# The first block's top-256 search moved into the attention and shared out over GpSimd, ScalarE and VectorE

## The chip, the cores and the metric

The kernel runs on the 8 cores of one Trainium2 chip. Each core does its own share of one layer step and the cores do not wait for each other in the stretch that is changed. The metric is the device time of the slowest core in microseconds (us). Three runs of the kernel before took 802.75, 803.66 and 856.7 us, the median is 803.66.

## The reference, cut to what matters

One layer of a streaming encoder: RMSNorm, one combined input projection, two groups of attention heads, an output projection, a feed-forward part. The change lies in the sparse group. For each query an indexer scores all admissible keys, and only the 256 best keys (topk is 256 here) are attended to:

```python
rel = jax.nn.relu(jnp.einsum('bqhd,bsd->bqhs', iqb, ik).astype(jnp.float32))
score = jnp.einsum('bqh,bqhs->bqs', iwb.astype(jnp.float32) * w_scale, rel)
adm = (qp[:, None] // CHUNK) >= k_chunk[None, :]
score = jnp.where(adm[None], score, -jnp.inf)
top_val, top_idx = lax.top_k(score, topk)
valid = jnp.isfinite(top_val)
...
s = jnp.einsum('bqjgd,bqnjd->bqjgn', qg, kg).astype(jnp.float32) * (dh ** -0.5)
```

The dense group (8 heads of latent attention) sweeps over all admissible keys with a plain softmax.

## The kernel before, in words

**Rows and blocks.** Each core owns two blocks of 128 query rows. Block 0 sees 1024 keys, block 1 sees 2048. The whole run is a chain of stages: projection of all rows (`project`, up to about 262 us of the span), attention (`attend_prompt`, about 262 to 548 us), output projection and feed-forward.

**The search.** For 128 queries at once the 256th largest score is found bit by bit. One step compares all scores with a trial bound `cand`, counts the hits into `cnt` (L88 for the sign, L93 for each of 31 bits, one VectorE instruction over 128x1024 or 128x2048 that both compares and counts), and sets the next bound with two instructions on one column (L89/L90, L94/L96, L98 for the last bit). After these 32 rounds come the choice steps: keys above the bound (L101), keys equal to it (L105), a running count of these (L108), the first of them that are still needed (L111), and a join of both sets (L1860). Each round needs the bound of the round ahead of it.

**Where the search stands before.** Block 0's scores are made inside the projection. Twelve of its steps run there on VectorE, three in each of the items 13 to 16 (an item is one tile of rows). The other 24 and the join run on VectorE in the first 16 fills of the attention. Block 1's search follows on VectorE, spread by weights (`SEARCH_WEIGHTS`) over the remaining fills, the slots and the first sparse slots.

**Fills.** The attention begins with 40 fills of matmul banks (`uses`, u = 0 to 39), which expand the latent rows: L fills (u = 0, 1, 8, 9, 18, 19, 28, 29) turn latent rows, K fills (2 to 5, 12 to 15, 22 to 25, 32 to 35) make keys, V fills (the rest) make values. TensorE fills (L52 to L54, L1593), ScalarE copies out (L1687 for L, twice L1690 for K, once L1694 for V), VectorE takes the low half of an L fill (L1846). With each of the first 16 fills go two index units of block 1: TensorE makes 128x512 products (L1526, L1527), ScalarE applies the relu (L1677), and an index add weights it and adds it to the score. Of the 32 adds 24 are VectorE's (L1834, L1839) and 8, every fourth, GpSimd's in two instructions (L1759, L1764). A relu waits for the add two units back, since there are two buffers.

**Slots.** Then come 32 slots, one head of one block each: dense block 0 (slots 0 to 7), dense block 1 (8 to 15), and 16 sparse ones. In the loop's turn s TensorE makes the scores of slot s+1 (L1547, for block 1 in two halves a and b), turns the probabilities of slot s (L1557) and adds values (L1572). VectorE takes the masked minimum of slot s+1 (L1819, a and b for block 1) with search steps between. ScalarE copies the turned probabilities of slot s (L1670), then takes the exponentials of slot s+1 (L1662), for block 1 both after minimum b. In slots 1 to 4 the sparse keys are turned as well (L1620, L1699, L1851). Sparse slots of block 0 need the chosen set of block 0, which SyncE spreads by DMA (`spread_rows(0)`, L1491, L1493); those of block 1 need that of block 1.

**Order.** Every engine runs its own list in program order; semaphores order the lists. An instruction that waits holds up all that is behind it on its engine.

## Time and profile before

| what | value |
|---|---|
| median of three runs | 803.66 us |
| the profiled execution, its own time | 805.11 us |
| its span, first to last instruction (core 6, the slowest) | 803.3 us |
| spans of the eight cores | 791.9 to 803.3 us |
| busy share of the span: TensorE, VectorE, ScalarE, GpSimd | 88, 62, 48, 34 % |
| projection / fills 0 to 15 / fills 16 to 39 | to 262 / 262 to 328 / 328 to 362 us |
| dense slots of block 0 / of block 1 / sparse slots | 362 to 404 / 404 to 472 / 472 to 548 us |

A row of the trace gives the start, the duration, the engine, the line, what is written from what is read, and in brackets the idle time of the engine just before with the instruction that ended it. The profiled execution stands 1.45 us above the median, so a sum made against it is lowered by that much to stand beside the median.

### The profile page before, as it was taken

The numbers are of one execution on the slowest core, as the hardware profiler recorded it, in microseconds if no ns is written. First come the engines' busy times: TensorE is split into PE (matmuls) and PEld (weight loads), VectorE is DVE, ScalarE is ACT, GpSimd is POOL, SyncE is SP. The second block draws the span as 40 slices with busy tenths as digits, with TensorE's granted clock in tenths as the row PEclk, the third lists the DMA queues.
The fourth block names the chain that finished last, engine by engine and source line by source line (L and its number), as shares of the span: only waits on it lengthen the run. The fifth ranks groups of instructions, "written<-read, shape, count | busy, mean of one in ns | idle before, by whom it ended". The sixth has DMA issues, their size and how long they took to land. (4 is left out here: it accounts for less than half of the span.)

```text
span 803.3 us, 12664 instructions; the slowest of 8 cores (791.9 to 803.3 us)
## 1 busy us (share of the span) xinstructions
PE 707.4 (88%) x4731; PEld 631.7 (79%) x4731; DVE 494.8 (62%) x922; ACT 386.7 (48%) x666; POOL 272.0 (34%) x327
## 2 busy tenths in 40 slices
PE   4879999998766777788899999996989999999994
PEld 4879998776755544665677788996989999999994
DVE  4544542367787899878869995333265666667332
ACT  5754435364454545454635456664154444444442
POOL 0144255262284223300200002850044556556550
PEclk9989999798988889999989999999899999999997
DMA  8868445833631810006000005102428566656731
GB/s 256 257 208 232 146 117 166 229 121 105 180 110 47 187 41 2 1 2 117 20 1 1 1 13 192 40 1 81 131 61 228 158 175 186 164 139 180 203 110 54
DMA packets 116117, 93.66 MB, mean 117 GB/s; under 512 B 22444, under 2 KB 105332, under 8 KB 115320
## 3 DMA queue, kind: packets, MB, share of 16 engines
q1 hardware_dynamic: 116056, 92.85, 41.4%
q8 instruction: 38, 0.62, 0.3%
q14 instruction: 23, 0.19, 0.1%
HBM read 81.82 MB, written 8.00 MB: 112 GB/s over the span
## 5 line engine op out<-in xcount | busy, mean ns | idle before, releaser
L1944 POOL TENSOR_TENSOR fw_w_lo<-fh_stage,fw_w_hi 128x1024 fp32r<-128x1024 f32 (+1 forms) x38 | 111.0, 2922 | 113.4 <-ACT fw_w_hi L1937 113.4
L52 PE MATMUL ff_bank<-fh_h_hi,fw_w_hi 128*128 128x260 f32 x352 | 100.0, 284 | 0.8 <-PEq L77 0.8
L54 PE MATMUL ff_bank<-fh_h_hi,fw_w_lo 128*128 128x260 f32 x352 | 100.1, 284 | 0.0
L53 PE MATMUL ff_bank<-fh_h_lo,fw_w_hi 128*128 128x260 f32 x352 | 99.9, 284 | 0.0
L52 PE MATMUL pj_zp<-pj_wk_hi,pj_xt_hi 128*128 128x304 f32 x256 | 84.9, 331 | 12.8 <-DVE pj_wk_lo L1249 10.3
L1670 ACT ACTIVATE pre_probt<-at_p_t 128x512 f32<-128x512 f32 x88 | 48.3, 595 | 74.0 <-PE at_p_t L1557 73.4
L53 PE MATMUL pj_zp<-pj_wk_lo,pj_xt_hi 128*128 128x304 f32 x256 | 81.7, 319 | 0.0
L54 PE MATMUL pj_zp<-pj_wk_hi,pj_xt_lo 128*128 128x304 f32 x256 | 81.4, 318 | 0.0
L1937 ACT ACTIVATE fw_w_hi<-fh_stage 128x2048 fp32r<-128x2048 f32 (+1 forms) x38 | 63.9, 1684 | 28.0 <-PE ff_bank L54 19.2
L1944 DVE TENSOR_TENSOR fw_w_lo<-fh_stage,fw_w_hi 128x1024 fp32r<-128x1024 f32 (+1 forms) x38 | 45.5, 1200 | 47.9 <-ACT fw_w_hi L1937 47.9
L815 POOL TENSOR_TENSOR pj_xt_lo<-pj_xt,pj_xt_hi 128x1024 fp32r<-128x1024 f32 x15 | 36.4, 2429 | 107.5 <-ACT pj_xt_hi L845 83.0
L93 DVE TENSOR_SCALAR_CACHE_REDUCE at_rel<-at_score,pre_bits 128x2048 bf16<-128x2048 f32 x31 | 72.6, 2342 | 0.2
L52 PEld LDWEIGHTS ff_bank<-fh_h_hi,fw_w_hi 128*128 128x128 f32 x352 | 66.9, 190 | 1.6 <-issue 1.2
L54 PEld LDWEIGHTS ff_bank<-fh_h_hi,fw_w_lo 128*128 128x128 f32 x352 | 66.9, 190 | 0.0
L53 PEld LDWEIGHTS ff_bank<-fh_h_lo,fw_w_hi 128*128 128x128 f32 x352 | 66.8, 190 | 0.0
L52 PEld LDWEIGHTS pj_zp<-pj_wk_hi,pj_xt_hi 128*128 128x128 f32 x256 | 52.7, 206 | 15.6 <-issue 13.4
L1572 PEld LDWEIGHTS at_p_o<-at_VA,pre_probt 128*128 128x128 f32 x384 | 47.8, 198 | 9.6 <-issue 8.7
L1662 ACT ACTIVATE at_prob<-at_prob,at_st 128x1024 f32<-128x1024 f32 (+1 forms) x48 | 49.9, 1072 | 7.7 <-DVE at_st L1819 7.7
L53 PEld LDWEIGHTS pj_zp<-pj_wk_lo,pj_xt_hi 128*128 128x128 f32 x256 | 52.8, 206 | 0.8
L54 PEld LDWEIGHTS pj_zp<-pj_wk_hi,pj_xt_lo 128*128 128x128 f32 x256 | 52.2, 204 | 0.0
L52 PE MATMUL ff_bank<-fw_a_hi,fw_w_hi 128*128 128x260 f32 x176 | 50.6, 288 | 0.7 <-issue 0.3
L1547 PE MATMUL at_p_s<-at_KA,pre_qa 96*128 96x512 f32 x96 | 47.4, 621 | 2.9 <-DMA pre_qa<-scr_qa 2.2
(347 smaller groups left out, 1821.6 us busy)
## 6 DMA issues: line engine op xcount, KB each, us to landing
fh_stage<-in_w_gate SPq DMA_DIRECT2D x22, 512.0 KB, 4.6
fh_stage<-in_w_up SPq DMA_DIRECT2D x22, 512.0 KB, 5.9
fh_stage<-in_w_down SPq DMA_DIRECT2D x16, 704.0 KB, 5.3
pj_xt<-in_xT SPq DMA_DIRECT2D x17, 512.0 KB, 4.8
pj_x<-in_x SPq DMA_DIRECT2D x17, 512.0 KB, 4.0
pq_w<-in_w_q SPq DMA_DIRECT2D x11, 512.0 KB, 6.2
wo_raw<-in_w_o SPq DMA_DIRECT2D x8, 512.0 KB, 5.2
out_p_latent<-pj_zk SPq DMA_DIRECT2D x16, 128.0 KB, 1.7
```

The lines of the kernel that those rows point to most:

```text
L52: pe.matmul(out, lhs[0], rhs[0], start=start, stop=False)
L53: pe.matmul(out, lhs[0], rhs[1], start=False, stop=False)
L54: return pe.matmul(out, lhs[1], rhs[0], start=False, stop=stop)
L93: step(dve.tensor_scalar(hit, score, thr, 0.0, ALU.is_ge, ALU.add, cnt))
L815: pool.tensor_tensor(xt_lo[n % 2][:, :, :], xt[n % 2][:, :, :], xt_hi[n % 2][:, :, :].bitcast(F32), ALU.subtract).then_inc(s_lo_pool, 1)
L1547: mm = pe.matmul(to, qa[:, h, :], KA[:, h, a:a + 512], start=True, stop=True)
L1572: mm = pe.matmul(to, probt[t_turn.at(n, f) % 2][:, b, :], vals, start=blk == 0, stop=blk == t.W // P - 1)
L1662: act.activation(to, to, ACT.Exp, bias=negm[:, slot_no[n, h]:slot_no[n, h] + 1], scale=-1.0).then_inc(t_exp.sem, 1)
L1670: act.activation(probt[a][:, :, :], p_t[a][:, :], ACT.Copy).then_inc(t_pt.sem, 1)
L1937: act.activation(self.w_hi[u % DEPTH][:, 0:w], self.stage[u % DEPTH][:, 0:w], ACT.Copy).then_inc(self.s_whi, 1)
L1944: eng.tensor_tensor(self.w_lo[a][:, at], self.stage[a][:, at], self.w_hi[a][:, at].bitcast(F32), ALU.subtract).then_inc(self.s_wlo[half], 1)
```

## The change

The 12 search steps leave the projection. In the attention the 32 rounds of block 0 are split in three: GpSimd marks the hits (a compare of 128x1024 scores with the bound, written as bf16), ScalarE sums the marks with a copy that accumulates, and VectorE sets the next bound (`next_bound`, two instructions on one column). `per_fill` says where: one round in every odd fill (20), one in each of the slots 0 to 7 (8), two in each of the slots 8 and 9 (4), each round at the end of its fill or slot on ScalarE and VectorE. The four choice steps and the join of block 0 come on VectorE in slots 10 to 13. All 32 index adds are VectorE's. Block 1's search is placed by new weights: 12 of its steps in the fills (9 before), and none after the dense slots. `spread_rows(0)` on SyncE's queue goes behind the load of block 1's queries, and each block has a column pair of its own for bound and count. The core of the diff:

```diff
+def next_bound(dve, step, i, cand, miss, cnt):
+    if i == 0:
+        step(dve.tensor_scalar(miss.bitcast(mybir.dt.int32), cnt, TOPK - 0.5, -1.0, ALU.is_lt, ALU.mult))
+        return dve.tensor_scalar(cand, miss, 1 << 30, None, ALU.bitwise_xor)
+    k = 31 - i
+    step(dve.tensor_scalar(miss, cnt, TOPK - 0.5, float(1 << k), ALU.is_lt, ALU.mult))
+    if k:
+        return dve.tensor_scalar(cand, cand, miss, 1 << (k - 1), ALU.bitwise_xor, ALU.bitwise_xor)
+    return dve.tensor_tensor(cand, cand, miss, ALU.bitwise_xor)
...
-                for n in searched(i):
-                    steps[n][1]()
...
-    by_dve = [q % late.U < late.U - 1 for q in index]
-    MASK_SLOT = [1, 20]
+    per_fill = [u % 2 for u in range(len(uses))] + [1] * 8 + [2] * 2 + [0] * (len(slots) - 10)
+    MASK_SLOT = [14, 18]
+    CHOICE_SLOT = 10
-    SEARCH_WEIGHTS = [0] * (INDEX_FILLS + 1) + [0.8] * (len(uses) - INDEX_FILLS - 1) + [2.3] * 8 + [4.8] * 8 + [1] * 4
+    SEARCH_WEIGHTS = [0] * (INDEX_FILLS + 1) + [1.2] * (len(uses) - INDEX_FILLS - 1) + [2.3] * 8 + [4.8] * 8
...
-            spread_rows(0)
             t_fill.wait(sp, 0, segs[0].H * segs[0].C)
             sp.dma_start(qa, scr["qa"][:, :, 1 * P:2 * P]).then_inc(in_qa, 16)
+            spread_rows(0)
...
+            def count_hits(i):
+                act.wait_ge(s_hit, i + 1)
+                act.activation(hit[0], hit[0], ACT.Copy, accum_out=pre["search"][0][2]).then_inc(s_counted, 1)
...
+                for i in COUNTS_AT[u]:
+                    count_hits(i)
...
+                for i in COUNTS_AT[len(uses) + s]:
+                    count_hits(i)
...
+            for i in range(COUNTS):
+                if i:
+                    pool.wait_ge(s_bound, i)
+                bound = pre["search"][0][0].bitcast(F32) if i else 0.0
+                pool.tensor_scalar(hit[0], score[0][:, :], bound, None, ALU.is_ge).then_inc(s_hit, 1)
...
+            def set_bound(i):
+                cand, miss, cnt, _ = pre["search"][0]
+                dve.wait_ge(s_counted, i + 1)
+                next_bound(dve, step, i, cand, miss, cnt).then_inc(s_bound, 1)
...
-                for do in share(early[BEFORE_WEIGHTS:], u, INDEX_FILLS):
-                    do()
                 for k in index_after(u):
-                    if by_dve[k]:
-                        add(k)
+                    add(k)
+                for i in COUNTS_AT[u]:
+                    set_bound(i)
...
+                for i in COUNTS_AT[len(uses) + s]:
+                    set_bound(i)
```

VectorE in the projection, at the end of the search for the sample rows (the 32 new frames, tiles `pj_sample_...`), before:

```order
L364 TENSOR_TENSOR pj_sample_su<-pj_sample_su 32x1
L88 TENSOR_SCALAR pj_hit,pre_found<-pre_score 128x1024
L89 TENSOR_SCALAR pre_bits<-pre_found 128x1
L90 TENSOR_SCALAR pre_bits<-pre_bits 128x1
L93 TENSOR_SCALAR pj_hit,pre_found<-pre_score,pre_bits 128x1024
L94 TENSOR_SCALAR pre_bits<-pre_found 128x1
L96 TENSOR_SCALAR pre_bits<-pre_bits 128x1
L93 TENSOR_SCALAR pj_hit,pre_found<-pre_score,pre_bits 128x1024
L94 TENSOR_SCALAR pre_bits<-pre_found 128x1
L96 TENSOR_SCALAR pre_bits<-pre_bits 128x1
L408 TENSOR_SCALAR pj_sample_chosen,pj_sample_st<-pj_sample_score,pj_sample_su 32x544
```

and of the change, at the same place (the lines of the changed file are 13 higher here):

```order
L377 TENSOR_TENSOR pj_sample_su<-pj_sample_su 32x1
L421 TENSOR_SCALAR pj_sample_chosen,pj_sample_st<-pj_sample_score,pj_sample_su 32x544
L422 TENSOR_SCALAR pj_sample_st<-pj_sample_st 32x1
L423 TENSOR_SCALAR pj_sample_hit<-pj_sample_score,pj_sample_su 32x544
L424 SCALAR_TENSOR_TENSOR pj_sample_score<-pj_sample_hit 32x544
```

The three steps that stood between the sample's last bound and its choice are gone; at the three later places of three steps it is the same.

VectorE in the first fills of the attention (`at_rel` holds a relu's result, `at_score` block 1's scores, `pre_score` block 0's), before:

```order
L1846 TENSOR_TENSOR lt_lo<-at_p_s,lt_hi 128x512
L93 TENSOR_SCALAR at_chosen,pre_found<-pre_score,pre_bits 128x1024
L94 TENSOR_SCALAR pre_bits<-pre_found 128x1
L96 TENSOR_SCALAR pre_bits<-pre_bits 128x1
L1834 TENSOR_SCALAR at_score<-at_rel,at_iws 128x512 x2
L1846 TENSOR_TENSOR lt_lo<-at_p_s,lt_hi 128x512
L93 TENSOR_SCALAR at_chosen,pre_found<-pre_score,pre_bits 128x1024
L94 TENSOR_SCALAR pre_bits<-pre_found 128x1
L96 TENSOR_SCALAR pre_bits<-pre_bits 128x1
```

and of the change:

```order
L1830 TENSOR_TENSOR lt_lo<-at_p_s,lt_hi 128x512
L1818 TENSOR_SCALAR at_score<-at_rel,at_iws 128x512 x2
L1830 TENSOR_TENSOR lt_lo<-at_p_s,lt_hi 128x512
L1823 SCALAR_TENSOR_TENSOR at_score<-at_rel,at_iws,at_mask 128x512 x2
L84 TENSOR_SCALAR pre_bits<-pre_found 128x1
L85 TENSOR_SCALAR pre_bits<-pre_bits 128x1
L1823 SCALAR_TENSOR_TENSOR at_score<-at_rel,at_iws,at_score 128x512 x4
L87 TENSOR_SCALAR pre_bits<-pre_found 128x1
L89 TENSOR_SCALAR pre_bits<-pre_bits 128x1
```

The 128x1024 comparisons are gone from VectorE's list; four adds stand between one bound (L84/L85, L87/L89) and the next.

VectorE in the dense slots of block 1 (L1819 is the minimum, with `at_zero` the half a, with `at_mask` the half b), one turn of the loop before:

```order
L1819 ISA at_prob,at_st<-at_p_s,at_zero 128x1024
L1819 ISA at_st 128x1
L93 TENSOR_SCALAR at_rel,pre_found<-at_score,pre_bits 128x2048
L94 TENSOR_SCALAR pre_bits<-pre_found 128x1
L96 TENSOR_SCALAR pre_bits<-pre_bits 128x1
L1819 ISA at_prob,at_st<-at_p_s,at_mask,at_st 128x1024
L1819 ISA at_st 128x1
L93 TENSOR_SCALAR at_rel,pre_found<-at_score,pre_bits 128x2048
L94 TENSOR_SCALAR pre_bits<-pre_found 128x1
L96 TENSOR_SCALAR pre_bits<-pre_bits 128x1
```

and of the change the turn of slot 8, from behind minimum a to its end (L106 is the comparison of block 1's search here, L1803 the minimum):

```order
L106 TENSOR_SCALAR at_rel,pre_found<-at_score,pre_bits 128x2048
L107 TENSOR_SCALAR pre_bits<-pre_found 128x1
L109 TENSOR_SCALAR pre_bits<-pre_bits 128x1
L1803 ISA at_prob,at_st<-at_p_s,at_mask,at_st 128x1024
L1803 ISA at_st 128x1
L106 TENSOR_SCALAR at_rel,pre_found<-at_score,pre_bits 128x2048
L107 TENSOR_SCALAR pre_bits<-pre_found 128x1
L109 TENSOR_SCALAR pre_bits<-pre_bits 128x1
L87 TENSOR_SCALAR pre_bits<-pre_found 128x1
L89 TENSOR_SCALAR pre_bits<-pre_bits 128x1
L87 TENSOR_SCALAR pre_bits<-pre_found 128x1
L89 TENSOR_SCALAR pre_bits<-pre_bits 128x1
```

Two bounds of block 0 (L87/L89) now end the turn, ahead of the next turn's minimum a.

## Rows read from the trace of the kernel before

**Rows 1.** Windows: stretch, its length, each engine's busy us, clock granted, DMA

```profile
262.00:328.00 66.00, 48.99 (x184) 33.78 (x184) 61.63 (x117) 34.33 (x62) 21.60 (x21) 0.92 0.31 70
404.00:472.00 68.00, 68.00 (x423) 53.10 (x422) 62.62 (x97) 32.01 (x47) 0.00 (x0) 0.96 0.00 1
```

**Rows 2.** Timeline of the projection: the sample's choice and what waits for it

```profile
226.38 1.22 DVE L88 TENSOR_SCALAR_CACHE_REDUCE pj_hit<-pre_score 128x1024 bf16<-128x1024 f32 x1
...
231.54 0.77 DVE L408 TENSOR_SCALAR_CACHE_REDUCE pj_sample_chosen<-pj_sample_score,pj_sample_su 32x544 bf16<-32x544 f32 x1
...
236.71 0.75 ACT L304 ACTIVATE pj_sample_prob<-pj_sample_prob,pj_sample_st 32x544 f32<-32x544 f32 x1 [4.50 <-DVE pj_sample_st L355]
...
237.60 0.68 PE L206 MATMUL pj_pb<-pre_ident,pj_sample_prob 32*128 32x32 f32 x5 [7.24 <-ACT pj_sample_prob L304]
```

**Rows 3.** Timeline of the projection's last instructions and the attention's first on TensorE

```profile
258.50 0.43 SPq L643 DMA_DIRECT2D out_p_ik<-pj_zk  x1
...
260.12 0.68 DVE L1155 TENSOR_TENSOR pre_KI<-pj_kbank,pre_KI 64x512 fp32r<-64x512 f32 x1
...
262.23 1.09 PE L1593 MATMUL at_p_s<-pre_ident,lt_rows 128*128 128x128 f32 x4 [5.68 <-PEq L77]
```

**Rows 4.** VectorE's groups by line, 262 to 328 us: count, busy us, mean ns

```profile
L93 DVE TENSOR_SCALAR_CACHE_REDUCE at_chosen<-pre_score,pre_bits 128x1024 bf16<-128x1024 f32 x20 | 25.5, 1275 | 0.2
L1839 DVE SCALAR_TENSOR_TENSOR at_score<-at_rel,at_iws,at_score 128x512 f32<-128x512 f32 x21 | 17.1, 841 | 0.5
...
L108 DVE TENSOR_TENSOR_SCAN pre_score<-at_chosen 128x1024 f32<-128x1024 bf16 x1 | 2.3, 2292 | 0.0
```

**Rows 5.** ScalarE, timeline: two relus, then the two copies of a K fill

```profile
272.17 0.60 ACT L1677 ACTIVATE at_rel<-at_p_i 128x512 f32<-128x512 f32 x1 [1.29 <-DVE at_score L1839]
272.67 0.59 ACT L1677 ACTIVATE at_rel<-at_p_o 128x512 f32<-128x512 f32 x1
...
273.14 1.21 ACT L1690 ACTIVATE at_KA<-at_p_s 64x512 f32<-64x512 f32 x2
```

**Rows 6.** ScalarE, timeline of the projection: a 128x1024 activation that accumulates

```profile
228.68 1.04 ACT L853 ACTIVATE pj_x<-pj_x 128x1024 f32<-128x1024 f32 x1
```

**Rows 7.** GpSimd's groups by line and shape, whole span

```profile
L1786 POOL TENSOR_TENSOR wo_lo<-wo_raw,wo_hi 128x1024 fp32r<-128x1024 f32 x8 | 19.0, 2374 | 0.6
...
L1784 POOL CAST wo_hi<-wo_raw 128x1024 fp32r<-128x1024 f32 x8 | 8.3, 1036 | 12.5 <-DMA wo_raw<-in_w_o 12.5
```

**Rows 8.** TensorE, timeline: the first matmul of two V fills in a row

```profile
355.25 0.39 PE L52 MATMUL at_p_s<-at_KB,lu_hi 128*128 128x512 f32 x1
...
356.61 0.39 PE L52 MATMUL at_p_s<-at_KB,lu_hi 128*128 128x512 f32 x1
```

**Rows 9.** VectorE, timeline: two steps of block 1's search in a row

```profile
352.15 2.35 DVE L93 TENSOR_SCALAR_CACHE_REDUCE at_rel<-at_score,pre_bits 128x2048 bf16<-128x2048 f32 x1
...
354.98 2.35 DVE L93 TENSOR_SCALAR_CACHE_REDUCE at_rel<-at_score,pre_bits 128x2048 bf16<-128x2048 f32 x1
```

**Rows 10.** Timeline of the slots: first minimum, block 1's first and last, exponentials

```profile
362.33 1.22 DVE L1819 CUSTOM_DVE_ANT_0 at_prob<-at_p_s,pre_mask 128x1024 f32<-128x1024 f32 x1 [4.56 <-PE at_p_s L1547]
...
403.68 1.22 DVE L1819 CUSTOM_DVE_ANT_0 at_prob<-at_p_s,at_zero 128x1024 f32<-128x1024 f32 x1 [4.22 <-PE at_p_s L1547]
...
410.91 1.28 DVE L1819 CUSTOM_DVE_ANT_0 at_prob<-at_p_s,at_mask,at_st 128x1024 f32<-128x1024 f32 x1 [3.30 <-PE at_p_s L1547]
...
412.24 2.19 ACT L1662 ACTIVATE at_prob<-at_prob,at_st 128x1024 f32<-128x1024 f32 x2 [3.09 <-DVE at_st L1819]
...
412.64 1.22 DVE L1819 CUSTOM_DVE_ANT_0 at_prob<-at_p_s,at_zero 128x1024 f32<-128x1024 f32 x1 [0.44 <-PE at_p_s L1547]
...
470.24 1.28 DVE L1819 CUSTOM_DVE_ANT_0 at_prob<-at_p_s,at_mask,at_st 128x1024 f32<-128x1024 f32 x1
```

**Rows 11.** An index add beside GpSimd's, timeline

```profile
301.22 1.28 POOL L1764 TENSOR_TENSOR at_score<-at_rel,at_score 128x512 f32<-128x512 f32 x1
...
301.60 1.45 DVE L1839 SCALAR_TENSOR_TENSOR at_score<-at_rel,at_iws,at_score 128x512 f32<-128x512 f32 x1
```

More of the change, by code:

```diff
@@ L523, in project @@
         s_zst = pre["z_stored"]
-        KI, KR, score, chosen, mask = (pre[x] for x in ("KI", "KR", "score", "chosen", "mask"))
-        cand, miss, cnt, need = pre["search"]
+        KI, KR, score, mask = (pre[x] for x in ("KI", "KR", "score", "mask"))
         in_own, in_qconst, in_wqb = m.sem("own_in"), m.sem("q_const_in"), m.sem("w_q_b_in")
@@ L1385, in attend_prompt @@
     index = list(range(HI * late.U))
-    by_dve = [q % late.U < late.U - 1 for q in index]
     INDEX_FILLS = len(index) // 2
-    added = [sum(x == by_dve[k] for x in by_dve[:k + 1]) for k in index]
-    MASK_SLOT = [1, 20]
+    per_fill = [u % 2 for u in range(len(uses))] + [1] * 8 + [2] * 2 + [0] * (len(slots) - 10)
+    COUNTS = 32
+    COUNTS_AT = [list(range(COUNTS))[sum(per_fill[:u]):sum(per_fill[:u + 1])] for u in range(len(per_fill))]
+    MASK_SLOT = [14, 18]
     KB_SLOTS = range(1, 5)
-    BEFORE_WEIGHTS = 0
-    SEARCH_WEIGHTS = [0] * (INDEX_FILLS + 1) + [0.8] * (len(uses) - INDEX_FILLS - 1) + [2.3] * 8 + [4.8] * 8 + [1] * 4
+    CHOICE_SLOT = 10
+    SEARCH_WEIGHTS = [0] * (INDEX_FILLS + 1) + [1.2] * (len(uses) - INDEX_FILLS - 1) + [2.3] * 8 + [4.8] * 8
     SEARCH_WEIGHTS += [0] * (len(uses) + len(slots) - len(SEARCH_WEIGHTS))
@@ L1750, in spread @@
                 pool.tensor_tensor(at, at, mask[n][:, :], ALU.add).then_inc(s_mask, 1)
-            def add(q):
-                h, u = divmod(q, late.U)
-                a, w = late.units[u]
-                pool.wait_ge(s_relu, q + 1)
-                r, to = rel[q % 2], score[1][:, a:a + w]
-                weight = iws[:, h:h + 1].broadcast_to([P, w])
-                pool.tensor_tensor(r, r, weight, ALU.mult).then_inc(s_wtd, 1)
-                pool.wait_ge(s_wtd, added[q])
-                if h:
-                    is_added(pool, q - late.U)
-                base = to if h else mask[1][:, a - (late.W - 1024):a - (late.W - 1024) + w]
-                pool.tensor_tensor(to, r, base, ALU.add).then_inc(s_add[False], 1)
             pool.memset(zero[:, :], 0.0).then_inc(s_zero, 1)
@@ L1770, in _ @@
             pool.memset(VB[:, :, :, DH:DH + 1], 1.0).then_inc(s_ones, 1)
-            pool.wait_ge(s_iw, 1)
-            pool.wait_ge(boot["mask_narrow"], 1)
-            for k in index:
-                if not by_dve[k]:
-                    add(k)
+            for i in range(COUNTS):
[3 more added lines that the diff above has]
+                pool.tensor_scalar(hit[0], score[0][:, :], bound, None, ALU.is_ge).then_inc(s_hit, 1)
             for s in range(len(slots)):
@@ L1861, in join @@
                     dve.wait_ge(s_choice, n + 1)
-                steps = search_steps(dve, step, scored, score[n][:, :], hit[n], chosen[n][:, :], cand, miss, cnt, need)
-                return steps[0 if n else EARLY_STEPS:] + [(1.06 * blocks[n].W, join)]
+                steps = search_steps(dve, step, scored, score[n][:, :], hit[n], chosen[n][:, :], *pre["search"][n])
+                return steps[0 if n else 32:] + [(1.06 * blocks[n].W, join)]
             plans = [search(n) for n in range(OWN)]
-            early = [do for _, do in plans[0]]
-            for do in early[:BEFORE_WEIGHTS]:
-                do()
+            choice = [found] + [do for _, do in plans[0]]
             dve.wait_ge(s_zero, 1)
@@ L2307, in build @@
                "y_stored": m.sem("y_stored"), "o_sample": m.sb("o_sample", [P, KD, MINE])}
-        bits, found = m.sb("bits", [P, 2], U32), m.sb("found", [P, 2])
-        pre["search"] = bits[:, 0:1], bits[:, 1:2], found[:, 0:1], found[:, 1:2]
+        bits, found = m.sb("bits", [P, OWN, 2], U32), m.sb("found", [P, OWN, 2])
+        pre["search"] = [(bits[:, n, 0:1], bits[:, n, 1:2], found[:, n, 0:1], found[:, n, 1:2]) for n in range(OWN)]
         with ExitStack() as early:
```

41 lines of the change are left out of this document (13 added, 28 removed).

## The prediction, made before the changed kernel ran

> **What bounds the kernel now.** The windows by stage come first. In the first 16 fills VectorE is busy 61.63 of 66 us and TensorE 48.99: VectorE sets the pace there [rows 1]. In the dense slots of block 1 it is the other way round: TensorE is busy 68.00 of 68 us, VectorE 62.62 [rows 1]. So work taken from VectorE pays in the fills, and work given to it in those slots has little room. The timeline of the projection shows where the early search steps stand: three steps run from 226.38 to 231.54, ahead of the sample rows' choice; ScalarE's exponential waits 4.50 us for the end of that choice, and TensorE then waits 7.24 us for the exponential [rows 2]. The groups by line give VectorE's prices in the first fills: 20 comparisons of 1275 ns against 21 adds of 841 ns on the mean [rows 4]. The first minimum comes at 362.33, so the fills take 100.1 us from TensorE's start at 262.23 [rows 3, 10]. The slots of block 0 last from there to 403.68, and the eight turns from slot 7 to the last minimum b from 403.68 to 470.24, 66.56 us [rows 10].
>
> **Projection.** Without the three steps (5.16 us) the choice starts that much earlier, and ScalarE can gain no more than the 4.50 us that it waited: -4.5. At the end the last instruction of VectorE ends at 260.80, that of SyncE's queue at 258.93 [rows 3]. VectorE's three last steps go, SyncE's end stays, so the attention starts 1.9 us earlier: -1.9. The bounds of both together are -1.9 (if TensorE meets something else after the wait) and -7.1.
>
> **Prices of a round.** GpSimd's mark does not occur in this trace. Its nearest rows are a cast of 128x1024 at 1036 ns and an operation on two tensors of the same size at 2374 ns [rows 7]. The mark reads one tensor, like the cast, so it is nearer to that row, and compares on top: I take 1.2 us, with 1.04 and 2.37 as bounds. ScalarE's sum is priced as the accumulating activation of 128x1024, 1.04 us [rows 6]. The two small instructions of the next bound are what lies between a comparison of 2.35 us and the next one's start, 2.83 - 2.35 = 0.48 us, of which some 0.04 is the readout: 0.44 [rows 9]. Three hand-overs at an estimated 0.1 us come on top (ScalarE started 0.05 us after VectorE's minimum ended at 412.19 in [rows 10]). One round is then 1.2 + 1.04 + 0.44 + 0.3 = 3.0 us.
>
> **Fills 0 to 15.** VectorE keeps 32 adds at 0.84 and 8 bounds at 0.44, 30.4 us, and stops being the bound. ScalarE takes its place: for a pair of K fills four copies at 0.60, four relus at 0.50 and a sum of 1.04, 5.4 us [rows 5, 6]; there are four such pairs, 21.8 us. For the four pairs of V and L fills TensorE is the slower: a V fill is six matmuls in 1.36 us, and the four index units of a pair are eight more, 2 x 1.36 + 8 x 0.227 = 4.5 us [rows 8], 18.1 us in all; I price L pairs alike. That is 40 us, and I add 3.5 for the start and for two engines that take turns as the bound: 43.5 against 66. A round of 3.0 us fits into a pair, so the mark costs nothing here. -22.5; if ScalarE's and TensorE's parts add up rather than overlap, each V and L pair costs some 2 us more, -14.
>
> **Fills 16 to 39.** Here VectorE was not full; now it has twelve steps of block 1 at 2.83 us [rows 9], twelve bounds at 0.44 and four low halves at about 0.68 (priced as the subtraction of [rows 3]): 34.0 + 5.3 + 2.7 = 42 us. The rounds run beside the steps: a step and a bound take 3.27 us, a round 3.0. A mark up to 1.5 us stays covered. With 2 us for K pairs (four copies and a sum are 3.4 us on ScalarE) it is 44 us against 34.3 before (328 to 362.33): +9.7. Both parts of the fills together: -12.8.
>
> **Slots 0 to 7.** Each turn gets a bound on VectorE and a sum on ScalarE behind its exponential; a step of block 1 covers the wait. Eight bounds are 3.5 us, of which the turns that TensorE paces hide some: +2.
>
> **Slots 7 to 14, where the change gives back.** The bound stands at the end of VectorE's turn, behind ScalarE's sum, which stands behind the exponentials, which wait for minimum b. From the start of minimum b that is 1.33 to the exponentials, 2.19 for them, 1.04 for the sum, 0.1 and 0.44: 5.1 us [rows 6, 10]. Queued behind the waiting bound is the next turn's minimum a, and TensorE, ScalarE and all later slots wait for that. Turn 7: minimum b came 7.23 us after minimum a, paced by TensorE [rows 10], so the turn is 7.23 + 5.1 = 12.3 us, where it was 8.96. Turn 8: minimum a 1.22 and one step 2.83, then 5.1, then a second whole round of 3.0, which nothing covers: 12.2. Turn 9 has one step more: 15.0. Turn 10 has two minima and two steps, 8.2. Turns 11 to 13 carry block 0's choice: above and equal (about 1.6 each, a comparison and what goes with it), scan 2.29, first and join (about 1.3 each, as a comparison) [rows 4], while turn 13 has one step and block 1's first choice of about 2.5 instead of two steps: 11.4, 10.5 and 10.5. Turn 14 is 3.6 up to minimum b. The sum is 83.7 against 66.56: +17.1.
>
> **Afterwards.** By its last minimum b TensorE has less left over from the turn before, and VectorE has no scan, first and join in the first sparse slots: -1.
>
> **Covered edits.** The eight adds taken from GpSimd are in the fills' sum. `spread_rows(0)` now waits for the join in turn 13; the turn of slot 15 needs it about 14 us later by the turns above; if its transfers took longer than that, the sparse slots would start late by what is missing. The mask work on GpSimd stands behind the last mark and long before its use.
>
> **Sum.** 805.11 - 4.5 - 1.9 - 12.8 + 2 + 17.1 - 1 = 804.0. The profiled execution was 1.45 above the median, so 802.6 beside the median of 803.66: I forecast 802.5, no measurable difference.
>
> **Rivals.** *The waits of turns 7 to 9 do not bind* (TensorE has work in stock and catches up): then the turns are what VectorE works, 8.96, 9.1 and 11.9 instead of 39.5 us, -9.6, which gives 793. For it speaks that TensorE was the one without idle time; against it that minimum a of the next turn stands behind the bound. *The other side: a slow mark.* At 2.37 us a round is 4.2 us, 0.9 above what covers it, in twelve rounds 10.8, and 1.17 in each of the turns 8 and 9: +13, 815.5. From a mark of about 1.55 us the kernel is slower than before. For it speaks that GpSimd's operation on two tensors takes 2374 ns; against it the cast [rows 7]. By the Trainium skill (GPSIMD Engine Reference, 4.1 Engine selection) elementwise work belongs on VectorE, with GpSimd about twice as slow for two inputs and roughly at line rate for one. By that rule this mark stays near 1.2 and the sum stands; no row before shows a compare on GpSimd. *The lists get in each other's way in the first fills*: ScalarE's sum stands ahead of the next fill's copies, and if mark, sum and copies run one after the other, a pair takes some 1.3 us more: eight pairs, +10.5, 813. *The mark and the adds shut each other out*: an add beside GpSimd's add took 1.45 us where the mean is 0.84 [rows 11]. If all eight marks of the first fills held up adds for their whole 1.2 us, +9.6, 812. Against it: after a bound ScalarE has copies of 1.2 us and a relu to do before the next add, and the mark is over by then. The Trainium skill (SBUF — State Buffer, Who interferes with whom) says that a VectorE instruction with two SBUF inputs and a GpSimd instruction that reads SBUF lock each other out in whole; the row above, stretched by 0.61 us, agrees with some such lock.
>
> **Chances and range.** The forecast (797 to 809) 0.48, no binding waits 0.15, slow mark 0.15, lists in each other's way 0.15, lock 0.07. Two per cent, 16 us, is about what a measurement of this kernel can tell from no change. Faster than 787.6 needs the first rival and more from the fills: 0.09. Slower than 819.7 needs the slow mark or the crossed lists and more: 0.10. Within: 0.81. The range 789.5 to 815.5 leaves out about 0.2, the outer halves of these cases.
>
> **What the profile would show.** Right: ScalarE's exponential of the sample some 4.5 us earlier; the attention's start about 6.4 us earlier; the first minimum about 87 us behind it; GpSimd's marks near 1.2 us; in turns 7 to 9 VectorE idle behind ScalarE's sums, and 84 us from block 1's first minimum to its last. Wrong: marks over 1.5 us with ScalarE waiting for them in the fills, or turns 8 and 9 near 9 us, or fills that still last 100 us.

## The result, and the profile after

The changed kernel took 828.82 us (median of four runs, 827.63 to 828.91) against 803.57 before: a ratio of 1.0314, with an interval of 1.0294 to 1.0335. It is slower by 25 us, where no measurable difference was forecast. The 803.57 counts a fourth run beside the three named above; one of the four, 856.7, was a slow run of the kind that every kernel here shows now and then, and the ratio leaves it out.

The head of the page of the kernel after (busy us of each engine, share of the span, instructions); the shares before are in the table ahead of the change:

```profile
span 827.0 us, 12696 instructions; the slowest of 8 cores (815.5 to 827.0 us)
PE 716.4 (87%) x4731; PEld 639.5 (77%) x4731; DVE 462.5 (56%) x866; ACT 419.6 (51%) x730; POOL 342.3 (41%) x343
```

VectorE lost 32 us of work, GpSimd gained 70, and the span grew by 24: work went from the shorter list into a longer way around. The stages tell where. Each figure of the table is the median over the eight cores of one profiled execution. The borders are the attention's first matmul, block 1's first comparison of 128x2048, the first minimum, block 1's first minimum a, its last minimum b and the last minimum of the sparse slots. The last stage, called the rest, ends with the core's last instruction. In the last line the granted clocks of fills 16 to 39, slots 0 to 7 and turns 7 to 14 stand as before → after.

| stage | before | after | change | forecast |
|---|---|---|---|---|
| start of the attention | 262.25 | 259.45 | −2.8 | −6.4 |
| fills 0 to 15 | 65.68 | 47.60 | −18.1 | −22.5 |
| fills 16 to 39 | 33.62 | 52.08 | +18.5 | +9.7 |
| slots 0 to 7 | 38.72 | 48.30 | +9.6 | +2 |
| turns 7 to 14 | 63.62 | 80.66 | +17.0 | +17.1 |
| sparse slots | 71.91 | 72.72 | +0.8 | −1 |
| rest | 260.19 | 260.47 | +0.3 | 0 |
| sum | | | +25.3 | −1.1 |
| clocks | .925, 1.00, 1.00 | .795, .83, .89 | | |

The windows of the kernel after on core 3, at these borders (columns as in [rows 1], to which they answer):

```profile
265.05:312.71 47.66, 43.34 (x184) 32.59 (x184) 29.48 (x54) 41.03 (x77) 26.06 (x13) 0.96 0.44 97
312.71:364.79 52.08, 32.55 (x109) 23.83 (x110) 38.16 (x76) 29.02 (x53) 31.26 (x11) 0.80 0.20 36
364.79:413.11 48.32, 41.77 (x212) 30.54 (x210) 36.10 (x67) 31.02 (x48) 19.89 (x7) 0.83 0.07 14
413.11:493.77 80.66, 71.16 (x395) 53.64 (x394) 65.54 (x104) 36.35 (x54) 22.02 (x9) 0.89 0.02 4
```

and of the kernel before, same core, the same second and third stage:

```profile
324.38:358.57 34.19, 28.10 (x109) 21.80 (x110) 26.16 (x40) 16.57 (x28) 2.50 (x2) 0.90 0.04 7
358.57:397.29 38.72, 33.12 (x204) 24.00 (x203) 33.82 (x53) 22.55 (x33) 4.21 (x2) 1.00 0.33 66
```

In fills 0 to 15 VectorE is busy 29.48 us of 47.66 and no longer the bound. In fills 16 to 39 no engine is full: TensorE 32.55, VectorE 38.16, GpSimd 31.26 of 52.08. Such a stage waits on a loop that passes from engine to engine: mark, sum, bound, next mark. In the slots TensorE's busy time rises from 33.12 to 41.77 us for about the same matmuls, at a granted clock of 0.83 where it was 1.00.

The loop itself, in the timeline of fills 16 to 39 after (core 3; start, duration, engine, line, what is written from what is read, idle time and what ended it):

```profile
317.44 2.84 POOL L1759 TENSOR_SCALAR at_chosen<-pre_score,pre_bits 128x1024 bf16<-128x1024 f32 x1 [1.71 <-DVE pre_bits L89]
...
320.32 1.06 ACT L1709 ACTIVATE at_chosen<-at_chosen 128x1024 bf16<-128x1024 bf16 x1 [2.43 <-POOL at_chosen L1759]
...
321.57 0.15 DVE L87 TENSOR_SCALAR pre_bits<-pre_found 128x1 uint32<-128x1 f32 x1 [1.52 <-ACT at_chosen L1709]
...
322.07 2.84 POOL L1759 TENSOR_SCALAR at_chosen<-pre_score,pre_bits 128x1024 bf16<-128x1024 f32 x1 [1.78 <-DVE pre_bits L89]
```

From mark to mark one round takes 4.63 us, of which the mark is 2.84. ScalarE waits 2.43 us for it, and VectorE 1.52 us for ScalarE, after its own step of block 1 is done. GpSimd's groups by line and shape, whole span, which answer to [rows 7]:

```profile
L1759 POOL TENSOR_SCALAR at_chosen<-pre_score,pre_bits 128x1024 bf16<-128x1024 f32 x31 | 88.1, 2841 | 93.7 <-DVE pre_bits L89 90.4 <-DVE pre_bits L85 3.2
...
L1768 POOL CAST wo_hi<-wo_raw 128x1024 fp32r<-128x1024 f32 x8 | 8.3, 1036 | 17.4 <-DMA wo_raw<-in_w_o 17.4
```

### The profile page after: what moved, and what is told of

It is laid out like the page before. It is cut to its first block and busy times, and to the rows that moved or that the text cites. A ratio compares the mean times of both kernels' runs of the same rounds, so it can differ in the third digit from the quotient of the medians.

```text
span 827.0 us, 12696 instructions; the slowest of 8 cores (815.5 to 827.0 us)
## 1 busy us (share of the span) xinstructions
PE 716.4 (87%) x4731; PEld 639.5 (77%) x4731; DVE 462.5 (56%) x866; ACT 419.6 (51%) x730; POOL 342.3 (41%) x343
## 5 line engine op out<-in xcount | busy, mean ns | idle before, releaser
L1759 POOL TENSOR_SCALAR at_chosen<-pre_score,pre_bits 128x1024 bf16<-128x1024 f32 x31 | 88.1, 2841 | 93.7 <-DVE pre_bits L89 90.4
L106 DVE TENSOR_SCALAR_CACHE_REDUCE at_rel<-at_score,pre_bits 128x2048 bf16<-128x2048 f32 x31 | 72.6, 2341 | 0.1
L1934 DVE TENSOR_TENSOR fw_w_lo<-fh_stage,fw_w_hi 128x1024 fp32r<-128x1024 f32 (+1 forms) x38 | 45.3, 1193 | 48.9 <-ACT fw_w_hi L1927 48.9
L1562 PEld LDWEIGHTS at_p_o<-at_VA,pre_probt 128*128 128x128 f32 x384 | 51.3, 211 | 19.4 <-ACT pre_probt L1660 11.8
L52 PEld LDWEIGHTS pj_zp<-pj_wk_hi,pj_xt_hi 128*128 128x128 f32 x256 | 52.3, 204 | 15.4 <-issue 13.5
L1537 PE MATMUL at_p_s<-at_KA,pre_qa 96*128 96x512 f32 x96 | 53.6, 691 | 8.7 <-ACT at_VA L1684 7.3
L1562 PE MATMUL at_p_o<-at_VA,pre_probt 128*128 128x65 f32 x384 | 51.3, 292 | 8.7 <-ACT pre_probt L1660 8.7
```

The lines of the kernel that those rows point to most:

```text
L52: pe.matmul(out, lhs[0], rhs[0], start=start, stop=False)
L106: step(dve.tensor_scalar(hit, score, thr, 0.0, ALU.is_ge, ALU.add, cnt))
L1537: mm = pe.matmul(to, qa[:, h, :], KA[:, h, a:a + 512], start=True, stop=True)
L1562: mm = pe.matmul(to, probt[t_turn.at(n, f) % 2][:, b, :], vals, start=blk == 0, stop=blk == t.W // P - 1)
L1759: pool.tensor_scalar(hit[0], score[0][:, :], bound, None, ALU.is_ge).then_inc(s_hit, 1)
L1934: eng.tensor_tensor(self.w_lo[a][:, at], self.stage[a][:, at], self.w_hi[a][:, at].bitcast(F32), ALU.subtract).then_inc(self.s_wlo[half], 1)
```

## The experiments

On the chip of the first four experiments the part behind the sparse slots lasted 16 us longer than in the other profiles (its clock 0.84 where it is 0.96), so a kernel is compared with the kernel before on its own chip, and stages are compared within the attention. There the chips agree where two runs have the same stage: fills 16 to 39 take 52.08 us in the kernel after and 52.07 in the run with 28 rounds, slots 0 to 7 48.30 and 48.18.

### What the mark costs

The mark of every round but the first becomes a cast of the same size:

```diff
-                pool.tensor_scalar(hit[0], score[0][:, :], bound, None, ALU.is_ge).then_inc(s_hit, 1)
+                if i:
+                    pool.tensor_copy(hit[0], score[0][:, :]).then_inc(s_hit, 1)
+                else:
+                    pool.tensor_scalar(hit[0], score[0][:, :], bound, None, ALU.is_ge).then_inc(s_hit, 1)
```

> The changed kernel, but from the second round on GpSimd's mark (2.84 us in the trace after) is a plain cast of the same 128x1024 scores to bf16, and every other bound takes the opposite comparison so that the bound stays a finite number; the first block's chosen keys are therefore left out of the computation. All waits, sums and places stay. Theory 'price of the mark': a round is mark + 1.8 us, so with a cast of about 1.04 us (the row on which I had priced it) the fills fall from 99.7 to about 87 us, slots 0 to 7 from 48.3 to about 41, the turns of block 1 from 80.7 to about 77, and the time from 828.8 to about 804. Rival 'the lists wait for each other whatever the mark costs': fills stay near 98 and the time stays above 818.

Measured: 828.3 us against 821.61, ratio 1.012 (1.0054 to 1.0187). The times in the expectation, 804 and 818, were for the other chip, so the stages decide. GpSimd's groups, 250 to 480 us:

```profile
L1760 POOL CAST at_chosen<-pre_score 128x1024 bf16<-128x1024 f32 x31 | 32.2, 1040 | 135.2 <-DVE pre_bits L89 131.2 <-DVE pre_bits L85 4.0
...
L1745 POOL TENSOR_SCALAR pre_chosen<-pre_chosen 128x1024 bf16<-128x1024 bf16 x1 | 1.0, 1043 | 29.9 <-DVE pre_chosen L1854 29.9
```

From the attention's first matmul to the last sparse minimum the kernel after takes 301.4 us, this one 281.9 and the kernel before 273.6 (sums of the stages). So the mark's price, 2.84 against 1.04, is 19.5 us of the 27.8 that the attention lost (18.3 if the whole stretch is taken core by core). With it gone the fills together last 88.0 us, for which the prediction had 87.5 (43.5 and 44), and the turns 77.0, both as expected; the slots keep 45.3, where 41 was expected. A rest of some 8 us stays: with the mark at the price of a cast the kernel is still 1.2 % slower than before, which on 803.6 would be about 813 us (an estimate), inside the forecast's range.

Next, five forms of the mark in turn, by `i % 5`:

```diff
...
+                if form == 1:
+                    mk = pool.tensor_scalar(h0, s0, bound, None, ALU.max)
+                if form == 2:
+                    mk = pool.tensor_scalar(h0.bitcast(F32), s0[:, 0:512], bound, None, ALU.is_ge)
+                if form == 3:
+                    mk = pool.tensor_copy(h0, s0)
+                if form == 4:
+                    mk = pool.tensor_scalar(h0[:, 0:512], s0[:, 0:512], bound, None, ALU.is_ge)
```

> One look for prices: the changed kernel with five forms of the mark in turn (round number modulo 5): the compare of 128x1024 f32 to bf16 as it is; the same with a maximum in place of the compare; a compare of 128x512 f32 to f32; a cast of 128x1024 f32 to bf16; the compare of 128x512 f32 to bf16. Which keys the first block chooses is left out of the computation. If the compare itself is what costs, the maximum is near 1.2 us and both half compares near 1.4. If it is the conversion to bf16, the maximum and the cast are near 2.8 as well and the f32 half is near 0.7. If it is the form with a bound per row (a pointer), the maximum is near 2.8 and the cast near 1.04.

Measured: 838.42 us in the profiled run against 821.61. GpSimd's groups, 250 to 480 us (L1761 compares, L1763 takes the maximum, L1765 and L1769 compare half the columns, L1767 is the cast):

```profile
L1763 POOL TENSOR_SCALAR at_chosen<-pre_score,pre_bits 128x1024 bf16<-128x1024 f32 x7 | 19.9, 2844 | 26.0 <-DVE pre_bits L89 22.0 <-DVE pre_bits L85 4.0
L1761 POOL TENSOR_SCALAR at_chosen<-pre_score,pre_bits 128x1024 bf16<-128x1024 f32 x6 | 17.1, 2846 | 19.3 <-DVE pre_bits L89 19.3
L1765 POOL TENSOR_SCALAR at_chosen<-pre_score,pre_bits 128x512 f32<-128x512 f32 x6 | 9.4, 1567 | 13.8 <-DVE pre_bits L89 13.8
L1769 POOL TENSOR_SCALAR at_chosen<-pre_score,pre_bits 128x512 bf16<-128x512 f32 x6 | 9.4, 1562 | 22.4 <-DVE pre_bits L89 22.4
L1767 POOL CAST at_chosen<-pre_score 128x1024 bf16<-128x1024 f32 x6 | 6.2, 1036 | 29.7 <-DVE pre_bits L89 29.7
```

The maximum costs what the compare costs, and an f32 result what a bf16 one does, so neither the comparison nor the bf16 output is the cause: what is left is the form with a scalar operand on f32 columns. From the two sizes, (2846 − 1562) / 512 is 2.5 ns a column, with about 0.28 us fixed. The first mark, whose bound is a constant, took 2.78, so reading the bound from memory is not it either. On bf16 columns the same form is cheap: the group L1745 in the experiment ahead took 1043 ns for 128x1024 bf16 from bf16 (one instruction, with two constants).

### Where the rounds stand

No rounds in slots 8 and 9:

```diff
-    per_fill = [u % 2 for u in range(len(uses))] + [1] * 8 + [2] * 2 + [0] * (len(slots) - 10)
-    COUNTS = 32
+    per_fill = [u % 2 for u in range(len(uses))] + [1] * 8 + [0] * 2 + [0] * (len(slots) - 10)
+    COUNTS = 28
```

> The changed kernel without its last four rounds, so that the slots 8 and 9 carry none (four bits of the first block's bound are left out of the computation). Theory: turns 8 and 9 lose the wait for sums and second round, 12.2 + 15.0 + 2 x 1.6 as forecast with the real mark against 8.7 + 11: the turns of block 1 fall from 80.7 to about 69 us, all other stages stay, the time is about 817. Rival: TensorE, not the waiting bound, paces these turns: they stay above 77 and the time above 825.

Measured: 836.75 us in one run against 821.61, turns 7 to 14 at 70.29 where they were 80.66 and 69 was expected. The four rounds in slots 8 and 9 cost 10.4 us; the time of 836.75 does not speak for the rival, since it comes from the slower chip. Their timeline after (core 3), turn 8 from minimum b to the next minimum a:

```profile
425.94 1.28 DVE L1803 CUSTOM_DVE_ANT_0 at_prob<-at_p_s,at_mask,at_st 128x1024 f32<-128x1024 f32 x1
427.27 2.19 ACT L1652 ACTIVATE at_prob<-at_prob,at_st 128x1024 f32<-128x1024 f32 x2 [1.27 <-DVE at_st L1803]
429.36 1.04 ACT L1709 ACTIVATE at_chosen<-at_chosen 128x1024 bf16<-128x1024 bf16 x1
430.60 0.15 DVE L87 TENSOR_SCALAR pre_bits<-pre_found 128x1 uint32<-128x1 f32 x1 [0.66 <-ACT at_chosen L1709]
431.10 2.84 POOL L1759 TENSOR_SCALAR at_chosen<-pre_score,pre_bits 128x1024 bf16<-128x1024 f32 x1 [6.10 <-DVE pre_bits L89]
433.97 1.06 ACT L1709 ACTIVATE at_chosen<-at_chosen 128x1024 bf16<-128x1024 bf16 x1 [3.48 <-POOL at_chosen L1759]
435.15 0.15 DVE L87 TENSOR_SCALAR pre_bits<-pre_found 128x1 uint32<-128x1 f32 x1 [4.15 <-ACT at_chosen L1709]
435.48 1.21 DVE L1803 CUSTOM_DVE_ANT_0 at_prob<-at_p_s,at_zero 128x1024 f32<-128x1024 f32 x1
435.66 3.67 PE L1562 MATMUL at_p_o<-at_VA,pre_probt 128*128 128x65 f32 x16 [4.30 <-ACT pre_probt L1660]
```

This is what the prediction described: sum behind exponentials, bound behind sum, a second whole round that VectorE waits out (4.15 us idle), minimum a behind it, and TensorE, which had no idle time in this stage before [rows 1], idle 4.30 us.

Rounds in the fills only:

```diff
+    per_fill = [u % 2 for u in range(len(uses))] + [0] * 8 + [0] * 2 + [0] * (len(slots) - 10)
+    COUNTS = 20
```

> The changed kernel with rounds in the fills alone, 20 of 32 (twelve bits are left out of the computation). It prices slots 0 to 7: if the eight rounds there cost what the trace shows, 48.3 us become about 39, as before, and with turns 8 and 9 as in the run with 28 rounds the time is about 806. If slots 0 to 7 are slow for another reason (the lower clock carried over from the fills), they stay above 44 and the time above 811.

Measured: 828.38 us in one run against 821.61; slots 0 to 7 at 42.43, between the two expectations. With no round in them they are still 3.7 us longer than before, at a clock of 0.89. The cores of this run show what that is. From the first minimum to block 1's first minimum a, core 0 and core 4 (columns as in [rows 1]):

```profile
361.12:403.59 42.47, 37.54 (x204) 27.20 (x202) 33.81 (x53) 23.53 (x34) 4.14 (x2) 0.89 0.07 16
364.19:403.61 39.42, 33.90 (x204) 24.18 (x203) 33.82 (x54) 23.42 (x34) 4.20 (x2) 0.98 0.11 23
```

The lists are the same, the clock is not. Cores 4 and 7, at 0.98, take 39.4 and 39.5 us, close to the 38.7 before; the other six, at 0.89 or 0.90, take 42.2 to 43.0. So some 3 of the 3.7 us are the clock. On core 0 it stands at the lower level (0.50 of full speed) for the first 2.5 us, which comes over from the fills, where TensorE waited and the clock was 0.79; and again from 373.4 to 380.2, after 9.8 us in which TensorE was busy 7.8. On core 4 TensorE was busy 8.6 of 10.5 us at that place and the clock stayed up; what parts the two is not shown.

The eight rounds of the slots add 5.9 (48.30 less 42.43), again with a lower clock, 0.83.

The 28 rounds again, with the bound of a turn moved from its end to behind the next minimum a:

```diff
                     minimum(*nxt, 0)
+                for i in (COUNTS_AT[len(uses) + s - 1] if s else []):
+                    set_bound(i)
...
-                for i in COUNTS_AT[len(uses) + s]:
-                    set_bound(i)
```

> The changed kernel with 28 rounds (four bits of the first block's bound are left out of the computation, as in the run with 28 rounds) and the bound of a slot set behind the next turn's first minimum. It prices the place of the bound in the changed kernel, with the mark's price unchanged: slots 0 to 7 from 48.2 to about 43 us if the waiting bound is what costs there, and 47 or more if the mark's 2.84 us does, since the loop of mark, sum and bound (4.6 us) is longer than a slot of 4.3 us in either place.

Measured: 813.77 us in one run against 800.98; slots 0 to 7 at 43.02 instead of 48.18, marks still 2844 ns. So 5.2 us hang on the place of one waiting instruction, at the mark's full price. Part of that is the clock, 0.89 here for 0.83; the two cores that stand at 0.98 here take 39.6 and 39.9 us, so rounds with a late bound cost little by themselves. The price of the mark counts as well while the bound is early: the cast gave back 3.1 us of the slots. In the kernel after, the bound stands ahead of the minimum and waits for the sum:

```profile
387.49 0.15 DVE L87 TENSOR_SCALAR pre_bits<-pre_found 128x1 uint32<-128x1 f32 x1 [1.22 <-ACT at_chosen L1709]
...
387.93 1.23 DVE L1803 CUSTOM_DVE_ANT_0 at_prob<-at_p_s,pre_mask 128x1024 f32<-128x1024 f32 x1
```

and here, behind it (core 6), it waits for nothing, as the sum runs beside the minimum:

```profile
388.45 1.22 DVE L1803 CUSTOM_DVE_ANT_0 at_prob<-at_p_s,pre_mask 128x1024 f32<-128x1024 f32 x1
388.47 1.04 ACT L1709 ACTIVATE at_chosen<-at_chosen 128x1024 bf16<-128x1024 bf16 x1
...
389.64 0.15 DVE L87 TENSOR_SCALAR pre_bits<-pre_found 128x1 uint32<-128x1 f32 x1
```

### The steps taken from the projection

The kernel before, once more, for its stages beside the next ones:

> The kernel before once more, with a profile, so that its stages stand beside those of the other runs of this call, on one chip. Median stages of the cores as in the first profile of before if the chip is the same kind: fills 99, slots 0 to 7 38.7, turns of block 1 63.6, sparse 72; what is left to the end was 16 us longer on the chip of the runs so far (granted clock 0.84 there against 0.96), and should be so here too if it is the chip and not the change.

Measured: 802.41 us against 800.77, attention's start at 260.97, all stages within 0.7 us of the first profile but the start (1.3 earlier). What lies behind the sparse slots takes 260.50 us, so the 16 us more in the first four runs belong to their chip.

The kernel before with its twelve early steps behind the sample's choice, six in each of the items 14 and 15:

```diff
-SEARCH_FROM = 13
+SEARCH_FROM = 14
...
-            return share(list(range(EARLY_STEPS)), i - SEARCH_FROM, N - SEARCH_FROM)
+            return share(list(range(EARLY_STEPS)), i - SEARCH_FROM, 2)
```

> The kernel before with its twelve early search steps moved in the projection from the items 13 to 16 (three each) to the items 14 and 15 (six each), so that none stands ahead of the sample's choice and none at the end. It does alone what the change did to the projection. As forecast in the prediction: 6.4 us earlier start of the attention, ratio 0.992. Rival from the trace after: the choice, coming earlier, falls beside GpSimd's subtractions, its compare takes 1.93 instead of 0.49 us and its scan 3.34 instead of 1.28, and only 2 to 4 us remain in all: ratio 0.995 to 0.998.

Measured: 804.58 against 800.77, ratio 1.005 (1.0032 to 1.0068), outside both expectations. The start comes later, at 265.75, since six steps in one item hold the item up: on core 3 TensorE waits 7.31 us for VectorE's instruction on `pj_zk` (L1149) behind the second six, where it waited 1.88 before. The choice is free of the steps and starts 5.2 us sooner behind the sample's last comparison, but it takes 8.6 us instead of 5.1, so TensorE's wait for the exponential falls only from 7.24 to 5.54 us (means of the cores). The kernel after shows the same. Its timeline (core 3):

```profile
232.15 2.41 POOL L833 TENSOR_TENSOR at_q_lo<-at_q_lo,at_q_hi 128x1024 fp32r<-128x1024 f32 x1
232.92 1.93 DVE L423 TENSOR_SCALAR pj_sample_hit<-pj_sample_score,pj_sample_su 32x544 bf16<-32x544 f32 x1
234.51 2.56 POOL L821 TENSOR_TENSOR pj_xt_lo<-pj_xt,pj_xt_hi 128x1024 fp32r<-128x1024 f32 x1
234.88 3.34 DVE L424 TENSOR_TENSOR_SCAN pj_sample_score<-pj_sample_hit 32x544 f32<-32x544 bf16 x1
...
240.60 0.75 ACT L317 ACTIVATE pj_sample_prob<-pj_sample_prob,pj_sample_st 32x544 f32<-32x544 f32 x1 [3.27 <-DVE pj_sample_st L368]
```

The same two instructions before (core 6):

```profile
232.53 0.49 DVE L410 TENSOR_SCALAR pj_sample_hit<-pj_sample_score,pj_sample_su 32x544 bf16<-32x544 f32 x1
233.05 1.28 DVE L411 TENSOR_TENSOR_SCAN pj_sample_score<-pj_sample_hit 32x544 f32<-32x544 bf16 x1
```

Before, GpSimd's two subtractions (L827, L815) ran beside the three search steps. With these gone, compare and scan fall beside the subtractions and last 1.44 and 2.06 us longer: the compare does so on all eight cores, the scan on five. On the other three the next comparison (L425), with two tensors, lasts 2.68 us instead of 0.77, so on every core the choice is 3.3 to 3.5 us longer.

### Versions that keep what paid

The kernel after with the twelve early steps back in the projection, 20 rounds of three engines (eight in fills 0 to 15, six each in fills 16 to 39 and slots 0 to 7), none in slots 8 and 9, and the weights of before:

```diff
+SEARCH_FROM = 13
+EARLY_STEPS = 12
...
+    per_fill = [int(u % 2 if u < 16 else u % 4 == 3) for u in range(len(uses))] + [1, 0, 1, 0, 1, 1, 1, 1] + [0] * (len(slots) - 8)
+    COUNTS = 20
...
+    CHOICE_SLOT = 8
```

> A version for the time: the changed kernel with the twelve early steps back in the projection (three in each of the items 13 to 16, as before) and only 20 rounds by three engines: eight in the first 16 fills (one per pair), six in fills 16 to 39 (one per four fills, 5.4 us, so that a round of 4.6 us fits beside), six in slots 0, 2, 4, 5, 6, 7; the choice of block 0 in slots 8 to 11; block 1's search by the weights of before. Theory (a round costs nothing where the list has more than 4.6 us between two bounds): fills 0 to 15 46 us against 66, fills 16 to 39 35 against 34, slots 0 to 7 43 against 39, turns of block 1 69 against 64, in all 9 us less than before: ratio 0.989. Rival (the lower clock spreads whatever waits are left): slots and turns lose 8 us more, ratio about 1.0.

Measured: 802.7 against 800.77, ratio 1.003 (1.0003 to 1.0057). Against the profile of the kernel before on the same chip the fills together are 17.9 us shorter, the slots 5.5 longer and the turns 11.6: 17 us for the 9 of the theory, as the rival had it, at clocks of 0.92 and 0.91.

The kernel before with only the last eight rounds of three engines, in every third of the fills 18 to 39, and the choice in slots 4 to 7:

```diff
+    per_fill = [int(u >= 16 and u % 3 == 0) for u in range(len(uses))] + [0] * len(slots)
+    COUNTS, BY_DVE = 8, 24
...
+    CHOICE_SLOT, CHOICE_SLOTS = 4, 4
```

> A second version for the time, built on the kernel before: twelve early steps in the projection and twelve more on VectorE in the first 16 fills (as before, where 24 and the choice stood there; eight index adds stay with GpSimd), then the last eight rounds by three engines in fills 18 to 39, one per three fills, and the choice in slots 4 to 7; block 1's search as before. Theory (VectorE is full in the slots, and every instruction put there lengthens them): fills 0 to 15 45 us against 65.7, fills 16 to 39 39 against 34, slots 0 to 7 38.7 plus the 8.2 us of the choice, turns of block 1 63.6 as before: 6 us less, ratio 0.992. Rival (waits in the fills lower the clock and the slots pay again): slots and turns together 8 us longer than that, ratio 1.003.

Measured: 805.93 against 801.64, ratio 1.0049 (1.0027 to 1.0071). Fills 0 to 15 take 53.7 us, not 45, fills 16 to 39 41.0, the slots 44.4 and the turns 65.6. Slots and turns together are as the theory had them (110.1 for 110.5) and the rival fell; the theory missed in the fills. There block 1's first comparison stands behind the first round's bound, which waits 3.7 us (core 2); the rest of the 8.7 us is not explained.

The first of these two with the late bound (the edit shown above):

> The hybrid with 20 rounds, with one edit: in the slots VectorE sets the bound of a turn not at the turn's end but behind the next turn's first minimum, so that no minimum stands behind a bound that waits for ScalarE's sum. If the waiting bound is what lengthens slots 0 to 7 (44.2 us in the hybrid, 38.7 before), they fall to about 41; if it is the work and the clock alone, they stay above 43. The turns of block 1 keep their 75 us, since the choice of 8.2 us is there and no round is. Ratio 0.999 or 1.003.

Measured: 799.72 against 801.64, ratio 0.9961 (0.9943 to 0.9979). The slots go from 44.23 to 40.51, the turns from 75.2 to 72.4. This one is faster than both kernels, by 0.4 % against before: the interval leaves out no difference, but the gain is small.

It again, with more of block 1's steps in the fills:

```diff
-    SEARCH_WEIGHTS = [0] * (INDEX_FILLS + 1) + [0.8] * (len(uses) - INDEX_FILLS - 1) + [2.3] * 8 + [4.8] * 8 + [1] * 4
+    SEARCH_WEIGHTS = [0] * (INDEX_FILLS + 1) + [1.05] * (len(uses) - INDEX_FILLS - 1) + [2.3] * 8 + [4.8] * 8 + [1] * 4
```

> The hybrid with the late bound, with block 1's weight in the fills raised from 0.8 to 1.05, so that 11 of its steps instead of 9 stand in fills 16 to 39, where VectorE has idle time left, and fewer in the turns. Theory (VectorE's work fills the turns): turns 72.4 to about 69 us, fills 38.0 to about 39, ratio 0.993. Rival (the turns are paced by TensorE's low clock): turns stay at 72, ratio 0.997 or more.

Measured: 798.67 against 800.98, ratio 0.9965 (0.9943 to 0.9986). The turns fall to 69.3, as the theory had it, but slots and sparse slots give back 1.3 and 1.7: the same time as without the edit.

## Why the prediction missed

**Prices of a round, the step that failed.** The mark was taken at 1.2 us, between 1.04 and 2.37; it took 2.84, outside both bounds. The upper bound rested on a belief that was not in the rows, that an operation on one tensor costs no more than one on two. The rest of the formula holds: 1.04 + 0.44 + 0.3 beside a mark of 2.84 gives 4.62, and the trace shows 4.63. By the Trainium skill (GPSIMD Engine Reference, 4.1 Engine selection) GpSimd is roughly at line rate with one input. The measurement decides: 2.84 us here against 1275 ns for VectorE's compare with its sum [rows 4]; only the cast and the bf16 form come near it.

**The slow mark** was a rival, and the point from which it decides, 1.55 us, was passed. Its own arithmetic with the measured price gives (4.63 − 3.27) × 12 + 1.64 × 2 = 19.6 us; the cast in place of the mark gave back 19.5. That these agree is luck: the arithmetic has 16.3 in the fills and 3.3 in turns 8 and 9, the cast gave back 11.7 in the fills, 3.1 in the slots, 3.7 in the turns and 1.1 in the sparse slots.

**Fills 0 to 15** went −18.1, not −22.5, by the borders of the table, but the fills themselves went as worked out: their last bound is set 43.1 us after the start (median of the cores), for 43.5. A K pair lasts 5.44 us (sums of ScalarE at 276.23 and 281.67) for 5.4, the V and L pairs between them 4.6 to 4.9 for 4.5. The rest belongs to the next stage, whose first round nothing covers: block 1's first comparison (L101), the border, stands behind the bound of fill 17 and VectorE waits 4.15 us for that.

```profile
308.03 0.21 DVE L89 TENSOR_SCALAR pre_bits<-pre_bits 128x1 uint32<-128x1 uint32 x1
312.39 0.15 DVE L87 TENSOR_SCALAR pre_bits<-pre_found 128x1 uint32<-128x1 f32 x1 [4.15 <-ACT at_chosen L1709]
...
312.71 2.28 DVE L101 TENSOR_SCALAR_CACHE_REDUCE at_rel<-at_score 128x2048 bf16<-128x2048 f32 x1
```

**Fills 16 to 39**, counted from that last bound, take 56.5 us where 44 was forecast: twelve rounds of 4.63 are 55.6. With the cast they take 44.9, so this miss is the mark alone.

**Slots 0 to 7**, the second step that missed: +2 forecast, +9.6 measured. The prediction applied "queued behind the waiting bound is the next turn's minimum a" to turns 7 to 9 alone; it holds for every slot. And no term of the sum stood for TensorE's clock. Without rounds 3.7 us stay, some 3 of them the clock; the rounds add 5.9; the late bound takes 5.2 away and leaves 0.6, 43.02 less 42.43; the cast takes 3.1. These overlap and are not parts of one sum: a wait for the bound is longer by the mark, and TensorE's clock fell in the runs with such waits. How much of the 5.2 is idle time and how much clock no run separates.

**Turns 7 to 14** came to +17.0 for +17.1. The mechanism is in the rows above, but the agreement is partly luck: measured from minimum a to minimum a (medians of the cores), turns 7 to 9 took 8.9, 13.5 and 17.0 for 12.3, 12.2 and 15.0. Turns 8 and 9 carry the mark's 1.64 us more; with the cast they took 11.7 and 15.2. Turn 7 was overpriced by 3.4, since its half of 7.23 in [rows 10] was core 6's alone: there the clock stood at 0.50 from 400 to 409 us, and turn 7 took 8.96 us, where the other seven cores took 4.3 and 6.0. The base of 66.56 has the same 2.9 us too many (63.62 on the others), so in the difference they cancel. The rival without binding waits fell: TensorE waits in these turns.

**Projection.** The start came 2.8 us earlier, not 6.4. It moves by some us from run to run with what lies ahead of the sample's search, so the stretch from that search's last comparison to the attention's first matmul says more: 36.7 to 37.8 us in the six profiles with the early steps in their old places, 33.8 to 34.1 in the six without any (medians of the cores), 3.1 us less. The choice gave 1.7 of its 4.5: TensorE's wait for the exponential fell from 7.24 to 5.49 us and ScalarE's for the choice from 4.2 to 2.7 (means over the cores). The working took the choice's own duration as fixed; it grew by 3.3 to 3.5 us beside GpSimd. At the end 1.9 was nearly right: on core 3 TensorE's wait ahead of the attention fell from 5.67 to 4.01 us.

**Lock of mark and adds** did not come where it was looked for: the adds took 792 ns on the mean beside the marks of the first fills, against 841 [rows 4], and a mark 2.84 us with adds beside it or none. It came in the projection instead. The Trainium skill (SBUF — State Buffer, Who interferes with whom) lets the form of a VectorE compare that writes its accumulator run beside GpSimd, while one without it and an instruction with two inputs from SBUF can be shut out. The trace agrees on the compares: in fills 16 to 39 eleven accumulating compares of 128x2048 took 2338 ns beside the marks, 2343 before; the sample's compare without accumulator went from 0.49 to 1.93 us, and the one with two tensors on three cores from 0.77 to 2.68. On the adds, which read two tensors from SBUF, it does not, and the measurement decides. **Crossed lists** did not bind in the K pairs.

The forecast missed by 26.4 us in the stages (+25.3 for −1.1): 22.5 in the attention, of which some 19 hang on the mark, and 3.6 at its start. With the cast the attention is 3 us above its forecast, but by terms that nearly cancel: the slots 4.5 more, the turns 3.8 less. The time lay above the range because its upper end was built on 2.37 for the mark and nothing in it stood for a lower clock.

## What to carry to other kernels

An operation that the trace does not show has no upper bound in a row of another form; an engine's table of prices goes by form, type and size together, and a short run that times it comes ahead of the rebuild. Work shared out over three engines pays where the old engine was full and the new loop is covered, here in the first fills, and costs its whole length where nothing covers it. A waiting instruction belongs behind what others wait for: moving one bound behind one minimum was worth as much as a fifth of the loss. And a base read off one core, the slowest above all, can hold a stretch of low clock that the other seven do not have.
